# Modulation in plain fp32 on column strips, and a first norm that is turned before its modulation

## The chip, the cores and the metric

The kernel runs on one core of one Trainium2 chip. The metric is the device time of one launch in microseconds (us), the median over several launches. A core has five engines that run their own instruction streams and meet at semaphores: TensorE (PE; its weight loads are listed as PEld), VectorE (DVE), ScalarE (ACT), GpSimd (POOL) and SyncE (SP), which here only issues DMAs.

## What is computed

Two layers of a diffusion trunk over 640 tokens of width 1024 (512 latent tokens, 128 prompt tokens). Every sub-layer is preceded by an RMS norm with a shift and a scale, and followed by a gate, that all come from a conditioning vector. There are two such vectors, `c` for the latent tokens and `c_ctx` for the prompt tokens. Cut to what matters here:

```python
mod  = silu(cond) @ w_mod[layer] + b_mod[layer]      # cond (2, 1024) -> (2, 6 * 1024), for both layers
shift1, scale1, gate1, shift2, scale2, gate2 = split(mod, 6)
h = rmsnorm(x) * norm1_g * (1 + scale1) + shift1     # first norm of layer 0
x = x + gate1 * mixer(h)                             # layer 0: HGRN2 heads and windowed attention
h = rmsnorm(x) * norm2_g * (1 + scale2) + shift2
x = x + gate2 * peer(h)                              # product-key expert retrieval, the "trunk" below
```

`w_mod` is 2 x 1024 x 6144 in fp32, 48 MB in all. The product has only two rows of output, so each weight is read once and used twice.

## The kernel before

The program is four phases in a row. Each ends in a barrier of all engines, after which the next one starts (`phase`, L85).

**mod** (`modulation`, L156). The columns of the modulation are cut in chunks of 512 (`CHUNK`): 24 chunks of 2 MB of weights, laid out as 128 partitions x 8 k-slices x 512. This phase makes the first four (`FIRST`), which are shift and scale of the first norm. fp32 accuracy is got from fp32r products by splitting both factors: ACT copies a chunk rounded to fp32r (`w_hi`, L201), DVE subtracts it from the chunk (`w_lo`, L237), and PE multiplies both with a stationary `cond2` that has the high parts of the two conds in columns 0 and 1 and their low parts in columns 32 and 33 (L267, L271: 8 + 8 matmuls a chunk). DVE adds the rows 0 and 1, and 32 and 33, of the PSUM tile to the bias (L242, L244). ACT also squares the five blocks of 128 tokens for the norm (L206). The rows (scale already times gain) are written to the DRAM scratch `mod_rows` (L185).

**hgrn** (`hgrn`, L278). SP reads the rows back, broadcast to 128 partitions (`AB`, L349), and then loads the first head's weights `wfb` and `wqvg` (L355). The norm (`norm_parts`, L116) makes HY = X * rs * A + B on DVE, two instructions for each block of 128 tokens (L131, L134); PE turns the block (eight transposes, L143); ACT stores it in `HT` (L124), the operand of all projections. POOL meanwhile makes twelve constant tiles (`NCONST`, L393 to L410), for which PE waits. Then four heads follow, the first matmul being L573.

**att** (`attention`, L655). PE projects five blocks (16 matmuls each, L971) from `watt`. Then come 20 steps (`STEPS`, four groups of heads times five blocks), software-pipelined over the engines. In iteration q, DVE scales and masks the logits of step q (L926) and makes the negative maxima (L930, L933), ACT takes the exponentials (L845), PE makes the logits of q + 1 (L1004), the values of q - 2 (L1028) and the transposes of q - 1 (L1038), ACT stores what PE turned (L854) and the output (L858). The order on each engine is written out by hand. The other 20 modulation chunks (`LATER`) are threaded through this phase, one to an iteration, two ahead of q = 0 in the projections: a 2 MB load on SP's queue (L761) into one of two tiles, four half-chunk passes on ACT (L820) and DVE (L869), 16 matmuls on PE (L960), two or three row operations on DVE (`finish`, L877 to L886), and small DMAs on POOL's queue for bias, gain and result (L785, L794, L805).

**trunk** (L2436 is its end) does the expert retrieval of both layers and the odd mixer. It reads `mod_rows` and starts after the barrier that ends att.

Of the kernel before, what the change touches and what calls it, by code (L numbers as in the profile page):

```python
# [102 lines left out]

def norm_parts(sem, pre, X, H, HT, ident, AB, ab_landed, rs, tp):  # L116

    scaled, ready = sem(pre + "scaled"), sem(pre + "h_ready")
    turned, stored = sem(pre + "turned"), sem(pre + "stored")

    def act(eng):
        for b in range(NB):
            eng.wait_ge(turned, b + 1)
            eng.activation(HT[:, :, b * P:(b + 1) * P], tp[b % 2][:, :].rearrange("p (k t) -> p k t", k=KD),  # L124
                           ACT.Copy).then_inc(stored, 1)

    def dve(eng):
        for b in range(NB):
            c = cond_of(b)
            eng.wait_ge(ab_landed[c], 32)  # L130
            eng.scalar_tensor_tensor(out=H[:, b, :], in0=X[:, b, :], scalar=rs[:, b:b + 1],  # L131
                                     in1=AB[:, 0, c, :], op0=ALU.mult, op1=ALU.mult).then_inc(scaled, 1)
            eng.wait_ge(scaled, b + 1)
            eng.tensor_tensor(H[:, b, :], H[:, b, :], AB[:, 1, c, :], ALU.add).then_inc(ready, 1)  # L134

    def pe(eng):
        for b in range(NB):
            eng.wait_ge(ready, b + 1)
            if b >= 2:

                eng.wait_ge(stored, b - 1)
            for k in range(KD):
                last = eng.transpose(tp[b % 2][:, k * P:(k + 1) * P], H[:, b, k * P:(k + 1) * P], ident[:, :])  # L143
            last.then_inc(turned, 1)

    return act, dve, pe, stored, NB

# [3 lines left out]
LO = 32  # L153


def modulation(nc, X, HT, ident, cond2, rs, io):  # L156

    def body(sb, ps, sem):
        condT = sb("condT", [P, KD, 2])
        sgm = sb("sgm", [P, KD, 2])  # L160
        w3 = sb("wmod", [P, 3, KD * CHUNK])
        rows = sb("rows", [2, 2 * D])
        gain = sb("gain", [2, D])
        w = [w3[:, 0, :], w3[:, 1, :], w3[:, 2, :], HT[:, :, :].rearrange("p k t -> p (k t)")[:, 0:KD * CHUNK]]
        w_hi = sb("w_hi", [P, 2, KD * CHUNK], F32R)
        w_lo = sb("w_lo", [P, 2, KD * CHUNK], F32R)
        cond_hi, cond_lo = cond2[:, :, 0:2], cond2[:, :, LO:LO + 2]
        out = [ps(f"modp{i}", CHUNK) for i in range(2)]
        junk = ps("junk", D)
        ss, rt = sb("ss", [P, NB]), sb("rt", [P, NB])  # L170
        squared, rooted, inverted = sem("squared"), sem("rooted"), sem("inverted")
        x_in, cond_in, small_in = sem("x_in"), sem("cond_in"), sem("small_in")
        w_in = [sem(f"wmod_in{i}") for i in range(FIRST)]
        sg_done, silu_done, cond_split = sem("sg_done"), sem("silu_done"), sem("cond_split")
        hi_done, lo_done = sem("hi_done"), sem("lo_done")
        chunk_done, high_added, chunk_read = sem("chunk_done"), sem("high_added"), sem("chunk_read")
        gained, rows_out, ident0, ident1 = sem("gained"), sem("rows_out"), sem("ident0"), sem("ident1")

        with nc.Block() as block:
            @block.sync  # L180
            def _(sp):
                for i in range(FIRST):
                    sp.dma_start(w[i], io["w_mod"][i, :, :]).then_inc(w_in[i], 16)
                sp.wait_ge(gained, 1)
                sp.dma_start(io["mod_rows"].rearrange("(c n) -> c n", c=2)[:, 0:2 * D], rows[:, :]).then_inc(rows_out, 16)  # L185
                sp.wait_ge(rows_out, 16)
# [2350 lines left out]
```

## Time and profile before

| what | value |
|---|---|
| median of 3 runs | 4163.0 us (4159.95 to 4166.7) |
| span of the profiled execution, first to last instruction | 4158.1 us |
| the profiled execution's time beside its span | not recorded apart from it; the median of the runs is 4.9 us over the span |
| PE busy | 3013.1 us (72%) |
| DVE busy | 3132.7 us (75%) |
| ACT busy | 1277.8 us (31%) |
| POOL busy | 1544.2 us (37%) |
| phases mod, hgrn, att, trunk start at | 0, 43.8, 352.3 and 581.2 us |

The span is that of one profiled execution. The starts of the phases are those of their first instructions. A timeline row gives start and duration in us, engine, source line, operation, output and inputs, how many instructions were merged in it, and in brackets the idle time of the engine before it with what ended it.

### The profile page before, as it was taken

What the parts mean: (1) busy time and instruction counts of PE and PEld (TensorE: products, weight loads), DVE (VectorE), ACT (ScalarE), POOL (GpSimd) and SP (SyncE); (2) the same over time, 40 slices, a digit from 0 to 9 for tenths busy, and PEclk for the clock granted to TensorE, in tenths of its full rate; (3) what the DMA queues carried; (4) which work ended last, traced back from release to release, by engine and by line L of the source; (5) the groups of instructions that cost most, each with busy time, mean ns of one, the idle gap of its engine ahead of it and who ended that gap; (6) DMA issues with size and microseconds to landing.
All of it is one profiled execution on the core that took longest, in us unless ns stands there. A gap on an engine that the chain in (4) does not pass through costs nothing.

```text
span 4158.1 us, 46833 instructions
## 1 busy us (share of the span) xinstructions
PE 3013.1 (72%) x15312; PEld 1065.2 (26%) x15312; DVE 3132.7 (75%) x7623; ACT 1277.8 (31%) x2903; POOL 1544.2 (37%) x1356
## 2 busy tenths in 40 slices
PE   6898878766676676766898877767767677666665
PEld 3665443211121111111232321122121212221111
DVE  4334966888888788888676778887878878778776
ACT  4231642221212122223668232142432412123111
POOL 0000103444454544544333334444434344444442
PEclk8999999897887877877999887788878788876776
DMA  4103747999999999999988999999999999999997
GB/s 164 44 29 108 255 166 291 414 426 426 427 425 422 422 412 419 423 418 385 348 300 323 352 356 425 425 421 425 401 419 418 414 423 411 427 417 426 426 426 316
DMA packets 229273, 1494.40 MB, mean 359 GB/s; under 512 B 26394, under 2 KB 49738, under 8 KB 56872
## 3 DMA queue, kind: packets, MB, share of 16 engines
q0 software_dynamic: 185792, 1342.45, 78.4%
q1 hardware_dynamic: 35364, 133.29, 8.5%
q10 hardware_dynamic: 7880, 15.76, 1.0%
q8 instruction: 116, 1.90, 0.2%
q14 instruction: 121, 0.99, 0.1%
HBM read 1488.02 MB, written 3.38 MB: 359 GB/s over the span
## 4 chain that ended last, share of the span: by engine, by line
DMA 24%; DVE 23%; PE 22%; issue 11%; ACT 4%; POOL 1%; DVEq 1%; ACTq 0%; POOLq 0%
DMA trunk_ring<-in_uv,trunk_index 24%; PE trunk_acc L2189 11%; DVE trunk_ring L1856 5%; DVE trunk_diag L1865 3%; PE trunk_qp L2146 2%; PE trunk_qp L2100 2%; PE trunk_qp L2226 1%; DVE trunk_onehot L1827 1%; DVE trunk_onehot L1831 1%; DVE trunk_pick L1834 1%; PE trunk_q L2139 1%; DVE trunk_work L1792 1%; POOL trunk_ring L1349 1%; PE trunk_acc L2226 1%; DVE trunk_besti L1797 1%
## 5 line engine op out<-in xcount | busy, mean ns | idle before, releaser
L2189 PE MATMUL trunk_acc<-trunk_ring,trunk_diag 64*64 64x512 f32 x10240 | 1744.5, 781 | 1013.2 <-DVE trunk_diag L1865 966.6
L1349 POOL DMA_INDIRECT trunk_ring<-in_uv,trunk_index x1280 | 1508.0, 1178 | 2043.5 <-PE trunk_acc L2189 1858.0
L1856 DVE CUSTOM_DVE_ANT_0 trunk_ring<-trunk_ring,HY 128x1024 f32<-128x1024 f32 x1280 | 1563.2, 1222 | 466.8 <-DMA trunk_ring<-in_uv,trunk_index 444.0
L1437 ACT ACTIVATE trunk_acts<-trunk_dots 128x1 f32<-128x1 f32 x1280 | 256.2, 202 | 2293.2 <-DVE trunk_dots L1856 2291.0
L2189 PEld LDWEIGHTS trunk_acc<-trunk_ring,trunk_diag 64*64 64x64 f32 x10240 | 343.8, 157 | 2232.4 <-DVE trunk_diag L1865 1950.0
L1865 DVE TENSOR_SCALAR trunk_diag<-ident,trunk_acts,trunk_gate 128x128 f32<-128x128 f32 x1200 | 413.2, 344 | 62.4 <-ACT trunk_acts L1437 62.1
L2146 PE MATMUL trunk_qp<-HT,trunk_wbuf 128*128 128x512 f32 x448 | 272.5, 692 | 0.0
L1437 ACT ACT_TABLE_LOAD x138 | 177.1, 1283 | 2.4
L1430 ACT ACTIVATE trunk_tmp<-trunk_acc 64x512 f32<-64x512 f32 x264 | 155.5, 589 | 6.5 <-PE trunk_acc L2189 3.7
L2146 PEld LDWEIGHTS trunk_qp<-HT,trunk_wbuf 128*128 128x128 f32 x448 | 72.2, 203 | 207.6 <-issue 207.6
L2100 PE MATMUL trunk_qp<-trunk_ring,HY 128*128 128x512 f32 x224 | 109.5, 627 | 0.0
L1856 DVE DVE_READ_ACCUMULATOR2_ANT trunk_dots<- 128x1 f32 x1280 | 105.5, 82 | 0.0
L419 POOL COPY hgrn_Vm<-hgrn_V 64x640 f32<-64x640 f32 x8 | 5.7, 718 | 266.7 <-ACT hgrn_V L449 266.5
L1419 ACT ACT_TABLE_LOAD x80 | 102.6, 1283 | 1.4
L2139 PEld LDWEIGHTS trunk_q<-HT,trunk_wbuf 128*128 128x128 f32 x768 | 92.7, 198 | 30.3 <-issue 29.0
L2139 PE MATMUL trunk_q<-HT,trunk_wbuf 128*128 128x128 f32 x768 | 97.0, 284 | 2.3 <-ACT HT L1390 2.3
L1789 DVE MAX8 trunk_best<-trunk_sc 128x8 f32<-128x128 f32 x160 | 39.5, 289 | 71.2 <-PE trunk_sc L2163 71.0
L1873 DVE TENSOR_TENSOR trunk_tmp<-trunk_tmp,trunk_G 128x1024 f32<-128x1024 f32 x66 | 80.5, 1220 | 5.8 <-ACT trunk_tmp L1430 5.8
L1875 DVE TENSOR_TENSOR X<-X,trunk_tmp 128x1024 f32<-128x1024 f32 x66 | 80.9, 1225 | 2.3
L573 PE MATMUL hgrn_D<-HT,hgrn_wfb 128*128 128x512 f32 (+1 forms) x256 | 72.9, 444 | 1.1 <-ACT HT L124 1.1
L593 PE MATMUL hgrn_D<-hgrn_wqvg,HT 128*128 128x256 f32 x320 | 69.7, 379 | 0.0
L593 PEld LDWEIGHTS hgrn_D<-hgrn_wqvg,HT 128*128 128x128 f32 x320 | 60.5, 190 | 8.1
(335 smaller groups left out, 3142.9 us busy)
## 6 DMA issues: line engine op xcount, KB each, us to landing
att_wm<-in_w_mod SPq DMA_DIRECT2D x12, 2048.0 KB, 8.1
trunk_wbuf<-in_w_q SPq DMA_DIRECT2D x24, 1024.0 KB, 9.2
trunk_ring<-in_uv,trunk_index POOLq DMA_INDIRECT x1280, 16.4
watt<-in_w_mod SPq DMA_DIRECT2D x8, 2048.0 KB, 8.1
trunk_wbuf<-in_w_lru SPq DMA_DIRECT2D x16, 1024.0 KB, 17.0
trunk_wbuf<-in_w_rg SPq DMA_DIRECT2D x8, 1024.0 KB, 8.8
mod_wmod<-in_w_mod SPq DMA_DIRECT2D x3, 2048.0 KB, 13.8
hgrn_wqvg<-in_w_hgrn_qvg SPq DMA_DIRECT2D x4, 1536.0 KB, 6.3
```

Of the source, the lines that this page charges most:

```text
L593: last = pe.matmul(dst, HT[:, k, b * P:(b + 1) * P], wqvg[:, k, P:3 * P], start=(k == 0), stop=(k == KD - 1))
L1349: pool.indirect_dma_start(ring[:, slot, :], None, uv[:, :], bass.IndirectOffsetOnAxis(ap=index[:, u % 2, s:s + 1], axis=0), element_offset ...
L1419: act.activation(expo[:, :], top[:, :], ACT.Exp, bias=negtop[:, 0:1], accum_out=total[:, 0:1]).then_inc(exp_done, 1)
L1430: last = act.activation(tmp[r * HALF:(r + 1) * HALF, c * 512:(c + 1) * 512], acc[acc_of(u)][c * HALF:(c + 1) * HALF, r * 512:(r + 1) * 512 ...
L1437: act.activation(acts[:, j:j + 1], dots[:, j:j + 1], ACT.Gelu_apprx_tanh).then_inc(act_done, 1)
L1856: dve.tensor_tensor_reduce(u_rows, u_rows, HY[:, b, :], 1.0, 0.0, ALU.mult, ALU.add, dots[:, j:j + 1]).then_inc(dot_done, 1)
L1865: dve.tensor_scalar(diag[:, g % NDIAG, :], ident[:, :], acts[:, j:j + 1], gate[:, u % 2, g % TOPK:g % TOPK + 1], ALU.mult, ALU.mult).then_ ...
L2100: last = pe.matmul(dst[:, lo:lo + 512], HY[:, b, k * P:(k + 1) * P], weights_of(k)[:, lo:lo + 512], start=(k == 0), stop=(k == KD - 1), sk ...
L2139: last = pe.matmul(q0[:, half * P:(half + 1) * P], wq[:, k * 2 * P + half * P:k * 2 * P + (half + 1) * P], HT[:, k, b * P:(b + 1) * P], st ...
L2146: return pe.matmul(qp[:, half * LS:(half + 1) * LS], wq[:, k * 2 * P + half * P:k * 2 * P + (half + 1) * P], HT[:, k, 0:LS], start=(k == 0 ...
L2189: last = pe.matmul(acc[acc_of(u)][c * HALF:(c + 1) * HALF, r * 512:(r + 1) * 512], diag[rows, g % NDIAG, rows], ring[rows, slot, D + c * 5 ...
L2226: last = pe.matmul(psum(i), w[:, k * 2 * P + c * P:k * 2 * P + (c + 1) * P], HT[:, k, tokens], start=(k == 0), stop=(k == KD - 1), skip_gr ...
```

## The change

1. **Plain fp32 on four column strips.** The split in high and low parts goes, with its ACT and DVE passes. PE multiplies fp32 weights directly: `strip_products` spreads the eight k-slices of a chunk over four strips of 32 output partitions (two rounds of four matmuls, each 128 rows x 32 columns). The stationary `condz` is zero but for columns that hold the two conds; a slice that starts q columns further left puts chunk q of a group of four (`QUAD`) in rows q and 4 + q of every strip.
2. **Strips summed once for four chunks.** After four chunks ACT copies the PSUM tile (`part`), and one product with `sel` (ones at equal strip rows) gives eight rows. DVE adds bias and gain on eight rows at once, POOL writes them.
3. **The loads** of the later chunks go to three tiles. Ten chunks are multiplied among the projections, two before the first logits, four in iterations 0 to 3 and four in 5 to 8; none in the other twelve.
4. **The first norm is turned early.** In mod, blocks are scaled by their rs as they land (DVE), turned (PE) and stored raw in `HT` (DVE). The first four chunks are reduced to columns (`reduce`, part as stationary), so that scale and shift are values per partition, and are applied in place to `HT` (DVE for the latent tokens, ACT for the prompt tokens). No trip through DRAM, no broadcast.
5. **The first head's weights** are loaded by SP at the end of mod.

```diff
+def strip_products(pe, out, condz, w, q, r, first, last):
+    for j in range(QUAD):
+        k = r * QUAD + j
+        one = pe.matmul(out[j * STRIP:(j + 1) * STRIP, :], condz[:, k, QUAD - 1 - q:QUAD - 1 - q + STRIP],
+                        w[:, k * CHUNK:(k + 1) * CHUNK], start=first and r == 0, stop=last and r == 1,
+                        skip_group_check=True)
+    return one
...
@@ modulation, SP
-                for i in range(FIRST):
-                    sp.dma_start(w[i], io["w_mod"][i, :, :]).then_inc(w_in[i], 16)
-                sp.wait_ge(gained, 1)
-                sp.dma_start(io["mod_rows"].rearrange("(c n) -> c n", c=2)[:, 0:2 * D], rows[:, :]).then_inc(rows_out, 16)
+                for n, i in enumerate(order):
+                    for r in range(2):
+                        sp.dma_start(w[n][:, r * half:(r + 1) * half], io["w_mod"][i, :, r * half:(r + 1) * half])\
+                            .then_inc(w_in[n][r], 16)
+                sp.dma_start(wfb[:, :, :].rearrange("p k n -> p (k n)"), io["w_hgrn_fb"][0, :, :]).then_inc(head_in, 16)
+                sp.dma_start(wqvg[:, :, :].rearrange("p k n -> p (k n)"), io["w_hgrn_qvg"][0, :, :]).then_inc(head_in, 16)
+                sp.wait_ge(head_in, 32)
@@ modulation, ACT
-                    act.activation(w_hi[:, i % 2, :], w[i], ACT.Copy).then_inc(hi_done, 1)
+                for b in range(NB):
+                    root_mean_square(b)
+                for n in range(2):
+                    copy_part(n)
+                act.wait_ge(columns_done, 2)
+                act.wait_ge(raw_stored, NB)
+                finish_prompt(range(0, QUAD))
+                for n in range(2, FIRST):
+                    copy_part(n)
+                act.wait_ge(columns_done, 4)
+                finish_prompt(range(QUAD, KD))
@@ modulation, DVE
+                def normalise(b):
+                    dve.wait_ge(rooted, b + 1)
+                    dve.reciprocal(rs[:, b:b + 1], rt[:, b:b + 1]).then_inc(inverted, 1)
+                    dve.wait_ge(inverted, b + 1)
+                    dve.tensor_scalar(HY[:, b, :], X[:, b, :], rs[:, b:b + 1], None, ALU.mult).then_inc(scaled, 1)
+                def store_raw(b):
+                    dve.wait_ge(turned, b + 1)
+                    dve.tensor_copy(HT[:, :, b * P:(b + 1) * P], tp[b % 2][:, :].rearrange("p (k t) -> p k t", k=KD)).then_inc(raw_stored, 1)
+                def finish_sample(ks):
+                    for k in ks:
+                        dve.tensor_scalar(HT[:, k, 0:LS], HT[:, k, 0:LS], ABT[:, 1, k, 0:1], ABT[:, 0, k, 0:1], ALU.mult, ALU.add)
@@ hgrn
-        n_act, n_dve, n_pe, h_stored, n_stored = norm_parts(sem, "e_", X, YT, HT, ident, AB, mod_in, rs, [D0, D1])
...
@@ attention, SP
                 def later_chunk(j):
+                    if j >= WM:
+                        sp.wait_ge(used, j - WM + 1)
+                    sp.dma_start(wm[j % WM][:, :], io["w_mod"][FIRST + j, :, :]).then_inc(wm_in[j % WM], 16)
@@ attention, ACT
+                def copy_part(g):
+                    act.wait_ge(used, QUAD * (g + 1))
+                    if g:
+                        act.wait_ge(reduced, g)
+                    act.activation(part[:, :], MO, ACT.Copy).then_inc(parted, 1)
...
-                    if q + 2 + EARLY < LATER:
-                        for p in range(2):
-                            high_half(q + 2 + EARLY, p)
+                    if q in (3, 8):
+                        copy_part(3 if q == 3 else 4)
@@ attention, DVE
-                    if q + 1 + EARLY < LATER:
-                        for p in range(2):
-                            low_half(q + 1 + EARLY, p)
-                    if q + EARLY < LATER:
-                        finish(q + EARLY)
+                    if q in (2, 6, 11):
+                        finish({2: 2, 6: 3, 11: 4}[q])
@@ attention, PE
+                    if b in (2, 4):
+                        reduce(b // 2 - 1)
+                    for j in range(2 * b, 2 * b + 2):
+                        products(j)
...
+                for j in range(2 * NB, 2 * NB + 2):
+                    products(j)
                 logits(0)
                 for q in range(STEPS + 2):
-                    if q + EARLY < LATER:
-                        for p in range(2):
-                            products(q + EARLY, p, True)
                     if q + 1 < STEPS:
                         logits(q + 1)
-                    if q + 1 + EARLY < LATER:
-                        for p in range(2):
-                            products(q + 1 + EARLY, p, False)
+                    if q in (1, 5, 10):
+                        reduce({1: 2, 5: 3, 10: 4}[q])
+                    if q < QUAD:
+                        products(2 * NB + 2 + q)
+                    elif QUAD < q <= 2 * QUAD:
+                        products(2 * NB + 1 + q)
```

How the instructions of PE move, first in the mod phase. Before, PE multiplies a chunk's high and low parts, and the transposes of the norm stand in the next phase:

```order
L267 MATMUL mod_modp1<-mod_w_hi,cond2 34x512 x8
L271 MATMUL mod_modp1<-mod_w_lo,cond2 34x512 x8
L179 UNCONDITIONAL_BRANCH
L562 UNCONDITIONAL_BRANCH
L143 MATMUL hgrn_D0<-ident,HY 128x128 x8
L143 MATMUL hgrn_D1<-ident,HY 128x128 x8
```

With the change, the whole of the mod phase on PE and what follows (the branches are the phase's end):

```order
L116 MATMUL mod_modp0<-mod_wmod,condz 32x512 x8
L291 MATMUL mod_turn0<-ident,HY 128x128 x8
L291 MATMUL mod_turn1<-ident,HY 128x128 x8
L116 MATMUL mod_modp1<-mod_wmod,condz 32x512 x8
L291 MATMUL mod_turn0<-ident,HY 128x128 x8
L291 MATMUL mod_turn1<-ident,HY 128x128 x8
L291 MATMUL mod_turn0<-ident,HY 128x128 x8
L282 MATMUL mod_modr0<-sel,mod_part 128x2 x8
L116 MATMUL mod_modp0<-mod_wmod,condz 32x512 x8
L282 MATMUL mod_modr1<-sel,mod_part 128x2 x4
L116 MATMUL mod_modp1<-watt,condz 32x512 x8
L282 MATMUL mod_modr1<-sel,mod_part 128x2 x4
```

All five turned blocks stand ahead of the third chunk's products, and nothing but the columns and the last reduction follows the fourth chunk.

Then one iteration of the attention steps on PE, q = 3. Before (from the low products of one chunk to the next):

```order
L960 MATMUL att_A<-att_wlo,cond 34x512 x8
L1004 MATMUL att_A<-att_QT 128x128 x2
L960 MATMUL att_A<-att_whi,cond 34x512 x8
L1028 MATMUL att_A<-att_PT,att_VA 64x128 x2
L1028 MATMUL att_A<-att_PT,att_CV 64x128 x2
L1028 MATMUL att_A<-att_PT,att_VA 64x128 x4
L1038 MATMUL att_A<-ident,att_PR 128x128 x8
```

With the change the same iteration, and q = 4, which has no chunk:

```order
L992 MATMUL att_A<-att_QT 128x128 x2
L116 MATMUL att_A<-att_wm,condz 32x512 x8
L1016 MATMUL att_A<-att_PT,att_VA 64x128 x2
L1016 MATMUL att_A<-att_PT,att_CV 64x128 x2
L1016 MATMUL att_A<-att_PT,att_VA 64x128 x4
L1026 MATMUL att_A<-ident,att_PR 128x128 x8
L992 MATMUL att_A<-att_CKT,att_QT 128x128 x2
L992 MATMUL att_A<-att_QT 128x256 x2
L1016 MATMUL att_A<-att_PT,att_VA 64x128 x2
L1016 MATMUL att_A<-att_PT,att_CV 64x128 x2
L1016 MATMUL att_A<-att_PT,att_VA 64x128 x4
L1026 MATMUL att_A<-ident,att_PR 128x128 x6
```

Sixteen fp32r products became eight of plain fp32, and they left the place ahead of the logits.

## Rows read from the trace of the kernel before

**Rows 1.** Windows by stage: us, busy by engine, PE clock, DMA share, GB/s.

```profile
352.30:412.90 60.60, 60.60 (x192) 34.50 (x193) 26.31 (x31) 11.13 (x6) 4.88 (x11) 0.97 0.34 115
422.70:574.20 151.50, 123.01 (x778) 65.49 (x776) 145.78 (x263) 101.62 (x163) 19.24 (x37) 0.93 0.60 211
581.20:4158.10 3576.90, 2541.12 (x12986) 762.61 (x12986) 2815.46 (x7094) 1042.83 (x2576) 1507.98 (x1280) 0.81 0.97 398
```

**Rows 2.** Timeline, start to the first projection of the hgrn phase.

```profile
3.10 1.19 ACTq L194 DMA_DIRECT2D X<-in_x_prompt  x1
...
28.27 3.62 ACT L201 ACTIVATE mod_w_hi<-HT 128x4096 fp32r<-128x4096 f32 x1 [2.67 <-DMA HT<-in_w_mod]
...
43.79 0.63 POOL L393 MEMSET hgrn_reset<- 128x640 f32 x1 [41.70 <-POOLq L104]
...
48.14 0.24 POOL L410 TENSOR_SCALAR_AFFINE_SELECT hgrn_tri<-hgrn_tri 128x64 f32<-128x64 f32 x1
...
64.67 19.68 PE L573 MATMUL hgrn_D<-HT,hgrn_wfb 128*128 128x512 f32 x64 [1.11 <-ACT HT L124]
```

**Rows 3.** DMA, window 15 to 28 us: packets by queue (SP's q1, ACT's q10); issues to landing.

```profile
DMA packets 651, 5.47 MB, mean 421 GB/s; under 512 B 41, under 2 KB 41, under 8 KB 409
q1 hardware_dynamic: 276, 3.97, 71.4%
q10 hardware_dynamic: 375, 1.51, 28.4%
X<-in_x_prompt ACTq DMA_DIRECT2D x1, 512.0 KB, 27.9
```

**Rows 4.** Timeline: end of hgrn, and block projections of attention with one chunk.

```profile
350.52 0.88 DVE L558 TENSOR_SCALAR HY<-hgrn_D,hgrn_gn 128x640 f32 x1 [1.56 <-PE hgrn_D L642]
352.30 22.54 PE L971 MATMUL att_A<-watt,HT 128*128 128x512 f32 x64 [1.96 <-PEq L104]
...
374.49 2.22 PE L960 MATMUL att_A<-att_whi,cond 128*34 128x512 f32 x8
...
378.40 20.80 PE L971 MATMUL att_A<-watt,HT 128*128 128x512 f32 x64
```

**Rows 5.** Timeline, attention: one iteration, with a chunk.

```profile
452.72 1.09 PE L1038 MATMUL att_A<-ident,att_PR 128*128 128x128 f32 x8
...
453.57 2.09 PE L960 MATMUL att_A<-att_wlo,cond 128*34 128x512 f32 x8
...
454.93 3.72 ACT L820 ACTIVATE att_whi<-att_wm 128x2048 fp32r<-128x2048 f32 x2
...
465.20 4.49 DVE L869 TENSOR_TENSOR att_wlo<-watt,att_whi 128x2048 fp32r<-128x2048 f32 x2
...
469.60 0.67 DVE L877 TENSOR_TENSOR att_mrow<-att_A,att_mrow 2x512 f32<-2x512 f32 x1
```

**Rows 6.** Timeline, attention: the last steps, where no chunk is left.

```profile
566.46 0.49 PE L1004 MATMUL att_A<-att_QT 64*128 64x128 f32 x4 [1.92 <-DVE att_ns L933]
567.33 0.69 PE L1028 MATMUL att_A<-att_PT,att_CV 128*64 128x128 f32 x4
...
570.21 0.16 DVE L933 TENSOR_TENSOR att_ns<-att_nm,att_sink 128x2 f32<-128x2 f32 x1
...
574.06 0.16 DVE L933 TENSOR_TENSOR att_ns<-att_nm,att_sink 128x2 f32<-128x2 f32 x1
```

**Rows 7.** Matmuls on part of the array: two timeline rows, one group of the page.

```profile
452.19 0.61 PE L1028 MATMUL att_A<-att_PT,att_VA 128*64 128x128 f32 x8
...
903.72 1.95 PE L2189 MATMUL trunk_acc<-trunk_ring,trunk_diag 64*64 64x512 f32 x16
...
L2189 PEld LDWEIGHTS trunk_acc<-trunk_ring,trunk_diag 64*64 64x64 f32 x10240 | 343.8, 157 | 2232.4 <-DVE trunk_diag L1865 1950.0
```

**Rows 8.** The page's DMA issues: count, size, median us from issue to landing.

```profile
att_wm<-in_w_mod SPq DMA_DIRECT2D x12, 2048.0 KB, 8.1
```

**Rows 9.** Groups by line, first 420 us: busy us, mean ns of one | idle before.

```profile
L486 DVE TENSOR_SCALAR hgrn_Kf<-hgrn_Kf,hgrn_oml 128x640 f32<-128x640 f32 x4 | 2.2, 553 | 15.9 <-ACT hgrn_Kf L432 15.9
```

More of the change, by code:

```diff
@@ L112, in _ @@
                         start = after
[L116 to L146, printed above, removed]
 CHUNK = 512
@@ L160, in body @@
         sgm = sb("sgm", [P, KD, 2])
+        biasT = sb("biasT", [P, 2, KD])
+        gainT = sb("gainT", [P, KD])
+        ABT = sb("ABT", [P, 2, KD, 2])
         w3 = sb("wmod", [P, 3, KD * CHUNK])
[L162 to L167, printed above, removed]
@@ new lines, in body @@
+        tp = [ps(f"turn{i}", D) for i in range(2)]
+        x_in = [sem(f"x_in{b}") for b in range(NB)]
+        cond_in, bias_in, gain_in = sem("cond_in"), sem("bias_in"), sem("gain_in")
+        w_in = [[sem(f"wmod_in{i}_{r}") for r in range(2)] for i in range(FIRST)]
+        head_in = sem("head_in")
+        ident0, ident1, zeroed = sem("ident0"), sem("ident1"), sem("zeroed")
+        sg_done, cond_done, sel_done = sem("sg_done"), sem("cond_done"), sem("sel_done")
+        squared, shifted, rooted, inverted, scaled = (sem(n) for n in ("squared", "shifted", "rooted", "inverted", "scaled"))
@@ new lines, in copy_part, with finish_prompt @@
+                def copy_part(n):
+                    act.wait_ge(chunk_done, n + 1)
+                    if n >= 2:
+                        act.wait_ge(red_done, n - 1)
+                    act.activation(part[:, n % 2, :], out[n % 2][:, :], ACT.Copy).then_inc(part_done, 1)
+                def finish_prompt(ks):
+                    for k in ks:
+                        act.activation(HT[:, k, LS:T], HT[:, k, LS:T], ACT.Identity, scale=ABT[:, 1, k, 1:2],
+                                       bias=ABT[:, 0, k, 1:2])
@@ new lines, in finish_sample @@
+                def finish_sample(ks):
+                    for k in ks:
+                        dve.tensor_scalar(HT[:, k, 0:LS], HT[:, k, 0:LS], ABT[:, 1, k, 0:1], ABT[:, 0, k, 0:1], ALU.mult, ALU.add)
+                normalise(0)
+                for b in range(1, NB):
+                    normalise(b)
+                    store_raw(b - 1)
+                store_raw(NB - 1)
+                dve.wait_ge(bias_in, 16)
+                dve.wait_ge(gain_in, 16)
+                columns(0)
+                columns(1)
@@ new lines, in reduce, with turn @@
+                def reduce(n):
+                    pe.wait_ge(part_done, n + 1)
+                    for f in range(QUAD):
+                        one = pe.matmul(red[n // 2][:, n * ROWS + 2 * f:n * ROWS + 2 * f + 2], part[:, n % 2, f * P:(f + 1) * P],
+                                        sel[:, 0:2 * QUAD:QUAD], start=True, stop=True, skip_group_check=True)
+                    one.then_inc(red_done, 1)
+                def turn(b):
+                    pe.wait_ge(scaled, b + 1)
+                    if b >= 2:
+                        pe.wait_ge(raw_stored, b - 1)
+                    for k in range(KD):
+                        one = pe.transpose(tp[b % 2][:, k * P:(k + 1) * P], HY[:, b, k * P:(k + 1) * P], ident[:, :])
+                    one.then_inc(turned, 1)
@@ L275, in modulation, with hgrn @@
+                pe.wait_ge(cond_done, 2)
+                pe.wait_ge(sel_done, 1)
+                products(0)
+                for b in range(2):
+                    turn(b)
+                products(1)
+                for b in range(2, NB):
+                    turn(b)
+                reduce(0)
+                reduce(1)
+                products(2)
+                reduce(2)
+                products(3)
+                reduce(3)
     phase(nc, "mod", body)
-def hgrn(nc, X, HT, YT, watt, ident, rs, io):
+def hgrn(nc, HT, YT, wfb, wqvg, watt, ident, io):
```

359 lines of the change are left out of this document (151 added, 208 removed).

## Prediction

> **What bounds the kernel now.** I first cut the span into its phases by windows. The trunk holds 3576.9 of 4158.1 us at a DMA share of 0.97 [rows 1]. The change touches nothing in it, and it starts after a barrier, so whatever is won or lost before 581.2 us arrives at the end whole. The question is how long mod, hgrn and att take.
>
> Then the timeline. The first projection of hgrn starts at 64.67 us [rows 2]. Up to there PE does little: four chunks are split and multiplied, the rows go to DRAM and return, and the norm is scaled and turned block by block. In attention, the 20 steps take from 422.7 to 574.2 us, and DVE is busy 145.8 of these 151.5 us [rows 1]. So DVE bounds them, and its largest item is not attention: a chunk costs it 4.49 us for the low parts and 2 x 0.67 us for the row operations [rows 5], 5.8 us in all. Where the chunks have run out, consecutive maxima stand 3.85 us apart [rows 6]; the last two of the 19 intervals are like that, so the other 17 last (151.5 - 7.8) / 17 = 8.5 us each. ACT loses 3.72 us a chunk as well [rows 5].
>
> **First phase and norm.** The new order needs all bytes it loads and no more. Today 11.0 MB (four chunks of 2.10 MB, X with 2.62 MB) have landed at 3.10 + 27.9 = 31.0 us [rows 2, 3]. The first head's 2.62 MB are now behind them on SP's queue, at 421 GB/s [rows 3] 6.2 us more: 37.2 us. The other end is the arithmetic. The fourth chunk lands between 28.3 us [rows 2] and 31.0; behind it stand its products (1.9, below), a copy and a reduction (some 2 us together), and four scalings of 512 columns on DVE, 4 x 0.45 by 553 ns for 640 [rows 9], in all 6 us: 34 to 37. The two ends nearly meet; I take 37.2. The barrier costs 0.9 us (351.40 to 352.30) [rows 4]. Then POOL's constants are no longer covered: today they are made from 43.79 to 48.38 [rows 2] while the norm runs, and PE waits for them; now they stand alone, 4.6 us. So PE projects from 42.7 us instead of 64.67: **-22.0**. Everything that the norm did after the barrier (scale, shift, turn, store) lies under the loads now. The four heads keep their length.
>
> **What a chunk costs PE now.** Sixteen matmul instructions as before (an fp32 product is two in the trace), of 512 columns. On the full array 32 of 512 and 32 of 256 columns take 20.80 us [rows 4], so one of 512 takes 0.433 us, and sixteen one after another 6.9 us: the upper end. The lower end is four at a time. The trace has no 128 x 32 tiles. The nearest are the trunk's 64*64 tiles: four tiles at work, sixteen instructions in 1.95 us [rows 7], a fourth of 6.9 and little over. That has two tiles side by side and two on top of each other. Side by side alone stand the 128*64 tiles of the values: eight instructions of 128 columns from 452.19 to 452.72, 0.066 us each [rows 7, 5], against 0.108 (0.433 / 4) one by one. So side-by-side tiles overlap, in pairs at least. I take 1.9 us and keep 6.9.
> The Trainium skill (TensorE: Matmul & The Clock Gate, section on packing small matmuls by row and column tiling) gives 2.38 times for three column tiles. By that efficiency a chunk would be 2.2 us and the sum below 6 us less gain. The same section says that a weight load overlaps matmuls in flight only where the row group differs, which here it never does. That is a part of the first rival below, at a price of its own.
>
> **Projections.** The five blocks keep their 52.8 us. Before, two chunks stood among them, 3.9 us each (374.49 to 378.40) [rows 4]; now ten of 1.9 and two reductions of 0.87 (two instructions of 512): 20.7 for 7.8, **+12.9**. Loads don't hold them: two chunks per 14 us of PE, two times 2.1 MB at 421 GB/s being 10 us [rows 3].
>
> **Up to the first maxima.** Transposes and stores stay. Two chunks (3.8) instead of one's high half (2.0) stand ahead of the first logits: **+2**. The second of the two is loaded only when the ninth is used, 6 us earlier, which the transposes cover.
>
> **The 19 intervals between maxima.** Eleven without a chunk: 3.7 us (3.85 in the rows, the narrow blocks a little less) [rows 6]. Eight with one: PE has logits 0.87, values 1.02, transposes 0.85 [rows 5 to 7] and the chunk 1.9, in all 4.65, and waits a little within; 5.0. Three groups add a reduction, ACT's copy and one or two operations on DVE, about 1 us each. 11 x 3.7 + 8 x 5.0 + 3 = 83.7. From first to last maxima it was 151.5. **-67.8**. What is late next is no longer DVE but the ring of maxima, exponentials, transposes, store. The loads are its neighbour: eight chunks at 421 GB/s want 5.0 us each, just the step, with three tiles in flight.
> ACT issues the bias and gain DMAs at the start, under the first block; the last group is finished in iteration 11, so POOL's writes are long done at the barrier. Both cost nothing.
>
> **Sum.** -22.0 + 12.9 + 2 - 67.8 = -74.9. The profiled execution spans 4158.1 us, the median of the runs is 4.9 above it. 4158.1 - 74.9 + 4.9 = **4088 us**.
>
> **Rivals.**
> *Pairs only, or weight loads in the open* (0.15). Four strips that run two at a time make 6.9 / 2 = 3.45 us a chunk. Sixteen weight loads that stand between the matmuls come to much the same: 0.157 each with 64 columns [rows 7], say 0.1 with 32, 1.9 + 1.6 = 3.5. Twenty chunks add 1.6 each, 32, and the first phase 2: 4122. For it: nothing in the trace runs four side by side. Against it: 64*64 tiles, whose loads share row groups too, run at the full rate [rows 7].
> *Strips one after another* (0.05), the other side. A chunk costs 6.9, 5.0 more, twenty times: +100; in the first phase 20 us more on PE, of which some 12 show. 4088 + 112 = 4200, slower than today. It decides from a chunk of about 5.5 us on. Against it stand the side-by-side pairs.
> *The loads bind* (0.08). One load alone takes 8.1 us [rows 8]. If three in flight didn't share that latency, the eight product steps would be 8.1 instead of 5.0: +25, 4113.
> *The early norm is late* (0.10). Between 15 and 28 us X gets only 28% of the bytes [rows 3], since SP's packets are larger (3.97 MB in 276, ACT's 1.51 in 375). If the last block landed as late as now (31.0), then square, scale, turn and store of it stand ahead of chunks three and four on PE, about 9 us more: 4097. Half-chunk transfers should give X 40% and let it land near 20 us.
> *The forecast* (0.62), by itself 4075 to 4102: the lower end with product steps of 4.4 and plain ones of 3.5 (-7) and some trunk variation, the upper one with 2.2 us a chunk and PE's clock down while it waits.
>
> **How the numbers follow.** The range reaches from 4073 to 4124: it takes in forecast, late norm, loads and most of the pair case and leaves out the serial strips. A measurement of this kernel can tell some 8 us, 0.2%, from no change. Only serial strips are slower, and a chunk between 4.5 and 6 us would be level: faster 0.94, same 0.02, slower 0.04.
>
> **What would show it.** In the changed profile, sixteen strip instructions in about 1.9 us; if they take 3.5 or 6.9, a rival holds. The first projection near 42.7 us, with POOL's constants as what PE waits for. Maxima 5 us apart in iterations 0 to 3 and 5 to 8, under 4 elsewhere. Attention from about 330 to 506 us. PE idle for DMA at the products would be the load case. The trunk as long as before, 3577 us; if it were not, the sum's first premise would be wrong.

## The result and the profile after

| | us, median | runs | profiled execution: span | granted clock |
|---|---|---|---|---|
| before | 4161.48 (4154.7 to 4166.7) | 4 | 4158.1 | 0.830 |
| changed | 4136.27 (4131.27 to 4141.72) | 4 | 4133.1 | 0.827 |

The ratio is 0.994, with a 95% interval of 0.9925 to 0.9954: 25 us faster. The forecast was 4088, and its range ended at 4124. So the change pays, and by a third of what was forecast. Where the other 50 us are is told by the windows, cut at the same events as in [rows 1]: attention up to its first maxima, the 19 intervals between the maxima, the trunk.

```profile
339.48:426.70 87.22, 82.98 (x390) 40.35 (x390) 13.99 (x33) 7.42 (x12) 4.62 (x8) 0.97 0.82 323
426.70:504.09 77.39, 65.53 (x638) 39.56 (x638) 47.13 (x191) 43.21 (x131) 3.10 (x6) 0.98 0.46 190
511.19:4133.10 3621.91, 2551.65 (x12986) 764.91 (x12986) 2818.78 (x7094) 1042.46 (x2576) 1505.07 (x1280) 0.81 0.97 393
```

The intervals shrank from 151.5 to 77.4 us; DVE is busy 47.1 us in them instead of 145.8. The trunk has the same instructions on every engine as in [rows 1] (12986, 12986, 7094, 2576, 1280), the same DMA share of 0.97, and yet 3621.9 us instead of 3576.9. Its rate is 393 GB/s instead of 398. It starts at 511.19 us, with the instruction below; before, the same one stood at 581.17.

```profile
511.19 2.15 SPq L1260 DMA_DIRECT2D trunk_ring<-in_w_out  x4
```

So 70.0 us were won ahead of the trunk, and 45.0 were lost in it. By events, with the timeline:

| stretch | before | changed | difference | forecast |
|---|---|---|---|---|
| start to first projection of hgrn | 64.67 | 50.44 | -14.2 | -22.0 |
| heads, to the first product of attention | 287.6 | 289.0 | +1.4 | 0 |
| to the first maxima | 70.4 | 87.2 | +16.8 | +14.9 |
| 19 intervals | 151.5 | 77.4 | -74.1 | -67.8 |
| last maxima to the trunk | 7.0 | 7.1 | +0.1 | 0 |
| trunk | 3576.9 | 3621.9 | +45.0 | 0 |

**The first phase**, answering to [rows 2]: PE, ACT, DVE and POOL from the fourth turned block on, in the timeline.

```profile
24.66 1.09 PE L291 MATMUL mod_turn<-ident,HY 128*128 128x128 f32 x8 [1.88 <-DVE HY L227]
28.46 1.97 PE L291 MATMUL mod_turn<-ident,HY 128*128 128x128 f32 x8 [2.71 <-DVE HY L227]
30.22 3.41 PE L282 MATMUL mod_modr<-sel,mod_part 128*128 128x2 f32 x16
33.56 3.64 PE L116 MATMUL mod_modp<-mod_wmod,condz 128*32 128x512 f32 x16
37.92 1.05 PE L282 MATMUL mod_modr<-sel,mod_part 128*128 128x2 f32 x8 [0.72 <-ACT mod_part L185]
38.90 1.92 PE L116 MATMUL mod_modp<-watt,condz 128*32 128x512 f32 x16
41.55 1.05 PE L282 MATMUL mod_modr<-sel,mod_part 128*128 128x2 f32 x8 [0.72 <-ACT mod_part L185]
...
25.80 1.06 ACT L175 ACTIVATE HY<-X 128x1024 f32<-128x1024 f32 x1 [2.18 <-DMA X<-in_x_prompt]
27.44 1.08 ACT L185 ACTIVATE mod_part<-mod_modp 128x512 f32<-128x512 f32 x2
...
43.11 1.92 DVE L249 TENSOR_SCALAR HT<-HT,mod_ABT 128x512 f32<-128x512 f32 x4
45.78 0.63 POOL L418 MEMSET hgrn_reset<- 128x640 f32 x1 [43.42 <-POOLq L92]
50.14 0.24 POOL L435 TENSOR_SCALAR_AFFINE_SELECT hgrn_tri<-hgrn_tri 128x64 f32<-128x64 f32 x1
```

The last X block came at 25.8 us. Two orders held back work whose operands were there. On ACT the copies of the summed strips of chunks one and two stand behind all five row scales (27.44), though PE had multiplied both chunks by 21.8. On PE all five turned blocks and two reductions stand ahead of chunk three: it landed at 25.6 (issued at 4.2, 21.4 us to landing) and began at 33.56; chunk four landed at 30.7 (5.2 and 25.5) and began at 38.90. And PE ran the last transposes, the reductions and chunk three at half speed (3.64 us for 16 instructions, where chunk four takes 1.92). The last load, the first head's weights, landed at 38.0 us; the work of the phase ended at 45.0. Behind the barrier stand POOL's constants, 45.78 to 50.38, as forecast.

**A chunk on PE**, in attention: 16 in 1.92 us. **The intervals**, answering to [rows 6]: DVE's maxima, the first ones with a chunk, the last ones without.

```profile
352.70 1.92 PE L116 MATMUL att_A<-att_wm,condz 128*32 128x512 f32 x16
...
433.25 0.16 DVE L919 TENSOR_TENSOR att_ns<-att_nm,att_sink 128x2 f32<-128x2 f32 x1
439.27 0.16 DVE L919 TENSOR_TENSOR att_ns<-att_nm,att_sink 128x2 f32<-128x2 f32 x1
444.77 0.16 DVE L919 TENSOR_TENSOR att_ns<-att_nm,att_sink 128x2 f32<-128x2 f32 x1
...
497.83 0.16 DVE L919 TENSOR_TENSOR att_ns<-att_nm,att_sink 128x2 f32<-128x2 f32 x1
500.95 0.16 DVE L919 TENSOR_TENSOR att_ns<-att_nm,att_sink 128x2 f32<-128x2 f32 x1
504.09 0.16 DVE L919 TENSOR_TENSOR att_ns<-att_nm,att_sink 128x2 f32<-128x2 f32 x1
```

**The trunk.** The page's group of DVE's dot products over the gathered rows, first of before, then of the changed kernel: busy the same, but the idle time ahead of them that a gather ends has grown by 58 us.

```profile
L1856 DVE CUSTOM_DVE_ANT_0 trunk_ring<-trunk_ring,HY 128x1024 f32<-128x1024 f32 x1280 | 1563.2, 1222 | 466.8 <-DMA trunk_ring<-in_uv,trunk_index 444.0 <-DVE trunk_besti L1797 18.6 <-issue 0.6
```

```profile
L1849 DVE CUSTOM_DVE_ANT_0 trunk_ring<-trunk_ring,HY 128x1024 f32<-128x1024 f32 x1280 | 1562.5, 1222 | 525.3 <-DMA trunk_ring<-in_uv,trunk_index 501.8 <-DVE trunk_besti L1790 18.3 <-issue 1.4
```

The loss is spread over the whole trunk. Windows of 300 us at the same distance from its start, before and then changed (the last two columns are the DMA share and GB/s):

```profile
881.17:1181.17 300.00, 202.84 (x1075) 51.56 (x1078) 249.78 (x640) 68.99 (x188) 143.00 (x116) 0.81 1.01 426
1481.17:1781.17 300.00, 205.59 (x1100) 53.70 (x1096) 245.69 (x629) 63.69 (x179) 144.90 (x119) 0.83 1.01 422
```

```profile
811.19:1111.19 300.00, 199.98 (x1068) 50.20 (x1067) 245.77 (x632) 67.09 (x184) 139.66 (x115) 0.82 1.01 420
1411.19:1711.19 300.00, 208.55 (x1092) 54.46 (x1084) 241.96 (x615) 63.46 (x178) 143.28 (x117) 0.80 1.01 411
```

The queues are as full and carry less. So each packet takes longer; a packet is one row of 8192 B that a gather brings. The DMA records of the gathers (163,840 packets of 8192 B) say so: before, 158,080 of them took exactly 309 ns, the mean is 317.1; in the changed kernel 43,302 took 309, 53,327 took 312, 18,229 took 319, and the mean is 321.7. Over 16 engines, 163,840 x 4.6 ns / 16 = 47 us, enough for the whole loss of 45.

### The profile page after: what moved, and what is told of

The parts are those of the page before. It is cut to its first block, busy times and chain, and to the rows that moved or that the text cites. A ratio compares the mean times of both kernels' runs of the same rounds, so it can differ in the third digit from the quotient of the medians.

```text
span 4133.1 us, 46698 instructions
## 1 busy us (share of the span) xinstructions
PE 2979.7 (72%) x15354; PEld 1043.3 (25%) x15354; DVE 3001.9 (73%) x7553; ACT 1195.8 (29%) x2879; POOL 1524.1 (37%) x1322
## 4 chain that ended last, share of the span: by engine, by line
DMA 27%; DVE 23%; PE 21%; issue 11%; ACT 4%; POOL 1%; DVEq 1%; ACTq 0%; POOLq 0%
DMA trunk_ring<-in_uv,trunk_index 27%; PE trunk_acc L2182 11%; DVE trunk_ring L1849 5%; DVE trunk_diag L1858 3%; PE trunk_qp L2139 2%; PE trunk_qp L2093 2%; PE trunk_q L2132 1%; PE trunk_qp L2219 1%; DVE trunk_onehot L1820 1%; DVE trunk_onehot L1824 1%; DVE trunk_pick L1827 1%; DVE trunk_work L1785 1%; PE trunk_acc L2219 1%; DVE trunk_besti L1790 1%; PE trunk_sc L2156 1%
## 5 line engine op out<-in xcount | busy, mean ns | idle before, releaser
L594 PE MATMUL hgrn_D<-HT,wfb 128*128 128x512 f32 (+1 forms) x256 | 73.0, 444 | 7.8 <-POOL hgrn_tri L435 7.8
L614 PE MATMUL hgrn_D<-wqvg,HT 128*128 128x256 f32 x320 | 69.7, 379 | 0.0
L614 PEld LDWEIGHTS hgrn_D<-wqvg,HT 128*128 128x128 f32 x320 | 60.5, 190 | 8.0
## 6 DMA issues: line engine op xcount, KB each, us to landing
att_wm<-in_w_mod SPq DMA_DIRECT2D x20, 2048.0 KB, 11.2
```

The source lines that it names most:

```text
L614: last = pe.matmul(dst, HT[:, k, b * P:(b + 1) * P], wqvg[:, k, P:3 * P], start=(k == 0), stop=(k == KD - 1))
```

## The experiments

What differs for the gathers is not in the diff as a line. They write `trunk_ring`, a buffer of ten slots that is laid behind `X`, `ident`, `iota16`, `HY` and `HT`. The change drops two small tensors between `iota16` and `HY`, `cond2` and `rs0`, 1088 and 256 B per partition. With that, the ring's first byte in each partition moves from 79872, a multiple of 512, to 78528, which is 192 behind one. A slot of the ring is 8192 B, so every slot moves alike. That was the first theory; its rival was that the two new inputs had moved the gathered table in DRAM.

**Moving the buffer.** Each kernel is the changed one (or the one before) with an unused tensor ahead of `HY`:

```diff
+        ctx.enter_context(nc.sbuf_tensor("pad", [P, 80], F32))
         HY = ctx.enter_context(nc.sbuf_tensor("HY", [P, NB, D], F32))
```

80 columns are 320 B (a_ring_512), 16 are 64 B (a_ring_256), 48 in the kernel before are 192 B (b_ring_192).

> The changed kernel with 320 unused bytes per partition allocated ahead of HY, so that the trunk's gather ring starts at a multiple of 512 bytes of its partition, as in the kernel before; nothing else differs. In the changed kernel it starts 192 bytes past one. Theory (alignment of the ring slows every gathered packet): the median 8192-byte packet goes from 312 back to 309 ns, the trunk from 3622 to 3577 us, the whole to about 4091 us, ratio to before 0.983. Rival (something else made the trunk longer: the earlier start, the two new inputs in DRAM): no change, about 4136, ratio 0.994.

> The changed kernel with 64 unused bytes ahead of HY: the ring starts 256 bytes past a multiple of 512. If it is 256 bytes that the transfers want, this is as fast as a_ring_512, about 4091 us; if 512, it stays near 4136; if the cost grows with the odd part, it lies between.

> The kernel before with 192 unused bytes ahead of HY, so that its ring starts 192 bytes past a multiple of 512, as in the changed kernel. Alignment theory: slower than before by 45 us, about 4207, ratio 1.011, all of it in the trunk. Rival: as before, ratio 1.000.

The rival, the kernel before with two unused inputs of the new ones' sizes:

> The kernel before with the two small inputs that the change adds, b_modT and norm1_gT, declared and unused, so that the tables behind them may lie elsewhere in DRAM. Alignment theory: as before, ratio 1.000. Rival (place of the expert table in DRAM): slower by 45 us, ratio 1.011.

Then two places that are no multiple of 256 (128 and 192 B of padding):

> The changed kernel with 128 B of padding ahead of HY, so that the ring of the gathers starts at byte 78656 of its partition: 64 behind a multiple of 256. Theory (a ring off a multiple of 256 costs about 1.2%, whatever the rest): the time stays with the changed kernel's, about 4136 us (4128 to 4142), the packets of 8192 B above 315 ns in the mean. Rival (only some residues, such as the 192 behind 512 of the changed kernel, are slow): about 4093 us.

> The changed kernel with 192 B of padding ahead of HY: the ring starts at byte 78720, 128 behind a multiple of 256. If a multiple of 256 is what counts, this is as slow as the changed kernel, about 4136 us; if a multiple of 128 is enough, 4093 us, as with the ring at a multiple of 256 or 512.

All these moved `HY`, `HT` and the whole of the trunk's data with the ring. So the last two move the ring alone:

```diff
+        sb("pad_ahead", [P, 80])
         ring = sb("ring", [P, RING, 2 * D])
+        sb("pad_behind", [P, 48])
```

> The padded kernels so far moved HY, HT and everything of the trunk along with the ring. Here 320 B stand directly ahead of the ring and 192 B directly behind it: the ring alone goes to a multiple of 512, all else stays where the changed kernel has it, at 192 behind one. If the ring's place is what counts, the time is 4093 us (4090 to 4098). If it is the place of another tensor (HY, HT, the weights' buffers, the operands of PE and DVE), it stays at 4136 us.

> The counterpart: HY, HT and the rest of the trunk at multiples of 512 as in the kernel with 320 B of padding, the ring alone 192 behind one. If the ring's place is what counts, the time is about 4136 us (4130 to 4142); if another tensor's, 4093 us. A time between the two, here and in the other run, would share it out between the ring and the rest.

| kernel | ring starts, B behind a multiple of 256 | `HY` and `HT` start, B behind a multiple of 512 | us, median (runs) | to before, 95% | mean of a packet, ns |
|---|---|---|---|---|---|
| before | 0 | 0 | 4161.5 (4) | | 317.1 |
| changed | 192 | 192 | 4136.3 (4) | 0.9925 to 0.9954 | 321.7 |
| a_ring_512 | 0 | 0 | 4093.2 (5) | 0.9824 to 0.9851 | 317.2 |
| a_ring_256 | 0 | 256 | 4093.5 (4) | 0.9824 to 0.9854 | 317.1 |
| a_ring_64 | 64 | 320 | 4139.2 (4) | 0.9927 to 0.9958 | 321.3 |
| a_ring_128 | 128 | 384 | 4137.0 (4) | 0.9921 to 0.9952 | 321.5 |
| ring_on | 0 | 192 | 4093.0 (4) | 0.9821 to 0.9853 | 317.2 |
| ring_off | 192 | 0 | 4133.2 (4) | 0.9914 to 0.9948 | 321.1 |
| b_ring_192 | 192 | 192 | 4209.5 (4) | 1.01 to 1.0131 | 321.5 |
| b_two_inputs | 0 | 0 | 4162.0 (10) | 0.9992 to 1.001 | 317.3 |

The theory holds in every row. The ring's own place decides, a multiple of 256 is enough, and of the three distances tried (64, 128 and 192 B) none is better than another. The kernel before loses 48 us by 192 B of padding, as the changed kernel wins 43 by losing its offset. The rival falls: the new inputs cost nothing, and a_ring_512 and ring_on have them and are fast. Windows over the trunk of the changed kernel with the ring at a multiple of 512, and of the kernel before with it off:

```profile
512.07:4091.50 3579.43, 2539.42 (x12986) 761.67 (x12986) 2814.52 (x7094) 1042.67 (x2576) 1499.79 (x1280) 0.82 0.97 398
```

```profile
580.82:4208.50 3627.68, 2560.99 (x12986) 763.89 (x12986) 2817.74 (x7094) 1043.19 (x2576) 1506.01 (x1280) 0.81 0.97 392
```

With the ring alone moved back (ring_on), the dot products' idle time for gathers is 438.2 us, under the 444.0 of before:

```profile
L1851 DVE CUSTOM_DVE_ANT_0 trunk_ring<-trunk_ring,HY 128x1024 f32<-128x1024 f32 x1280 | 1563.6, 1223 | 460.5 <-DMA trunk_ring<-in_uv,trunk_index 438.2 <-DVE trunk_besti L1792 18.5
```

The Trainium skill (DMA: Bandwidth & Descriptors, section on how a descriptor splits into AXI transactions) says that a descriptor (one piece of a transfer, here a row) that starts at a multiple of 256 B is cut into transactions of 256 B. One that starts elsewhere begins with a transaction from the boundary below its start, whose unused bytes still cost beats of 32 B. The boundary of 256 is what the runs show too. By that rule, as an estimate, 8192 B would need 33 transactions instead of 32, and 262 beats instead of 256 with a start 192 B behind the boundary (2.3%), but only 258 (0.8%) with one 64 B behind. The measured packets don't follow it: they are 1.4 to 1.5% longer at 192 B (321.5 and 321.7 by 317.1) and 1.3% at 64 B (321.3). The page also speaks of reads, while here the side that moved is the one written. Why the price is this high, and the same for every distance, stays open.

**The strips.** Is it the four strips side by side that make a chunk cheap, or only that the split is gone? All eight k-slices are sent to the first strip; weights, loads and waits stay, and copy and sum read the first 32 partitions only.

```diff
-        one = pe.matmul(out[j * STRIP:(j + 1) * STRIP, :], condz[:, k, QUAD - 1 - q:QUAD - 1 - q + STRIP],
-                        w[:, k * CHUNK:(k + 1) * CHUNK], start=first and r == 0, stop=last and r == 1,
+        one = pe.matmul(out[0:STRIP, :], condz[:, k, QUAD - 1 - q:QUAD - 1 - q + STRIP],
+                        w[:, k * CHUNK:(k + 1) * CHUNK], start=first and k == 0, stop=last and k == KD - 1,
```

> With the ring at a multiple of 512, and all products of a chunk on the first strip of 32 columns, so that none can run beside one of another strip; weights, waits, transfers and the summing product stay. Theory (the strips run side by side, and that is what makes a chunk of 16 products 1.9 us instead of 6.9): a chunk of 16 takes about 6.9 us, the 19 intervals of the attention go from 77 to about 170 us, its first maxima come some 20 us later, the first phase some 10 us later: about 4093 + 120 = 4210 us (4180 to 4230). Rival (the side-by-side running is not the cause, the plain fp32 form without the split into parts is): 4093 to 4100 us.

Measured: 4190.87 us (4 runs), ratio to before 1.0052 to 1.0083: 98 us above a_ring_512, slower than the kernel before, and inside the expected 4180 to 4230. A chunk in the timeline, and the windows up to the first maxima and between them:

```profile
511.06 7.05 PE L116 MATMUL att_A<-att_wm,condz 128*32 128x512 f32 x16
```

```profile
344.47:492.10 147.63, 144.72 (x390) 55.13 (x390) 14.01 (x34) 7.39 (x12) 4.64 (x8) 0.98 0.57 206
492.10:606.00 113.90, 104.91 (x638) 48.37 (x638) 47.14 (x191) 43.19 (x130) 3.11 (x6) 1.00 0.30 109
```

Side by side is worth 7.05 - 1.92 = 5.13 us a chunk, a factor of 3.7. The theory holds; how the expectation shared it out does not. Twelve of the twenty chunks stand ahead of the first maxima, and that stretch grew by 60.4 us (147.6 against 87.2; 12 x 5.13 = 61.6), while the eight in the intervals cost 36.5 (113.9 against 77.4; 8 x 5.13 = 41, less what the waits there took up). I had expected 93 and 20. In the first phase, PE projects at 57.34 instead of 50.10, 7 us later and not 10.

**The first phase.** Two edits, on the changed kernel with its ring at a multiple of 512 (4093.2 us). In one, ACT copies the first parts as soon as three blocks are scaled, and PE turns blocks between the chunks:

```diff
@@ ACT
-                for b in range(4):
+                for b in range(3):
                     root_mean_square(b)
-                for n in range(2):
-                    copy_part(n)
+                copy_part(0)
+                root_mean_square(3)
+                copy_part(1)
+                root_mean_square(4)
+                copy_part(2)
+                copy_part(3)
...
-                for n in range(2, FIRST):
-                    copy_part(n)
@@ PE: products(2) and products(3) stay where they are between these
-                for b in range(2):
-                    turn(b)
+                turn(0)
+                turn(1)
...
-                for b in range(2, NB):
-                    turn(b)
+                turn(2)
                 reduce(0)
-                reduce(1)
...
+                turn(3)
+                reduce(1)
+                turn(4)
```

In the other, PE's `pe.wait_ge(consts, NCONST)` in hgrn goes from ahead of the first projections to behind the first two.

> With the ring at a multiple of 512; in the first phase the parts' copies on ACT stand behind the third to fifth row scales instead of behind all of them, PE turns and sums them between the chunks, and PE waits for the constants of the next stage only behind the first two projections. Theory (the order on ACT and PE, and the exposed constants, cost the 8 us by which the first projection came later than forecast): the first phase ends near 38 to 39 us instead of 45.0, PE projects at about 40 to 41 instead of 50.4, and the time is 4082 us (4080 to 4086) against 4093. Rival (the X blocks, 3.8 us apart, or the last chunk's landing set it): at most 3 us are won, 4090 us or more.

> The ring at a multiple of 512 and only PE's wait for the next stage's constants put behind its first two projections. If the constants were exposed by themselves (4.6 us between the start of that stage and the last constant), PE projects at about 46.6 instead of 50.4 and the time is 4089 us (4087 to 4091) against 4093. Rival: the projections' own wait behind it, for the first state or the weights, ends as late, and the time stays at 4093. With the order of the first phase alone (the other run) at 4085, the two would make the 16 us that both gave against 4093.

> The ring at a multiple of 512 and only the order of the first phase changed: the parts' copies on ACT behind the third to fifth row scales, PE turning and summing between the chunks. If the order was what kept the first phase until 45.0, it ends near 38 to 39, and the time is 4093 less what both edits gave and the other run did not: 4082 to 4086 us. Rival: without the other edit the constants hide the gain, 4090 us or more, and the two only pay together.

| kernel | first phase ends | PE projects | trunk starts | us, median of 5 | to before, 95% |
|---|---|---|---|---|---|
| a_ring_512 | 45.5 | 50.10 | 512.07 | 4093.2 | 0.9824 to 0.9851 |
| consts_behind | 49.0 | 49.35 | 508.00 | 4087.9 | 0.9808 to 0.9835 |
| order_of_norm | 38.8 | 43.47 | 503.29 | 4080.8 | 0.9793 to 0.9819 |
| both_edits | 39.6 | 39.89 | 499.28 | 4077.3 | 0.9783 to 0.981 |

"Ends" is POOL's first instruction of hgrn. The order pays: 6.6 us at the first projection, 8.8 at the trunk, 12.4 in the medians; the last is more than the 7 to 11 I expected. The constants pay too, 5.3 in the medians as against 4 expected. PE's first projection did not come at the expected 46.6, though, but at 49.35, since in the profiled execution of that kernel the phase ended 3.5 us later than in a_ring_512, its fourth chunk at half clock (3.64 us) where the other's ran at full (1.92). Put on top of the order, where no such thing disturbs, the constants give 3.6 us at the first projection (43.47 to 39.89), 4.0 at the trunk and 3.5 in the medians. The profiles and the medians of these kernels differ by 1 to 4 us, and the intervals of the ratios are 5 us wide to either side, so the share of each edit is known to some 3 us at best. Together they won 12.8 us at the trunk and 15.9 in the medians, to 4077.3, more than the expected 4080 to 4086. The forecast's end of the phase, 37.2 + 0.9 = 38.1, is met to 1.5 us (39.6): with the work no longer late, the loads end the phase. In both_edits:

```profile
23.39 0.95 PE L284 MATMUL mod_modr<-sel,mod_part 128*128 128x2 f32 x8
24.27 1.06 PE L116 MATMUL mod_modp<-mod_wmod,condz 128*32 128x512 f32 x8
25.92 1.07 PE L116 MATMUL mod_modp<-mod_wmod,condz 128*32 128x512 f32 x8 [0.58 <-DMA mod_wmod<-in_w_mod]
26.91 1.09 PE L293 MATMUL mod_turn<-ident,HY 128*128 128x128 f32 x8
...
30.66 1.92 PE L116 MATMUL mod_modp<-watt,condz 128*32 128x512 f32 x16
33.30 1.05 PE L284 MATMUL mod_modr<-sel,mod_part 128*128 128x2 f32 x8 [0.72 <-ACT mod_part L185]
39.89 10.33 PE L596 MATMUL hgrn_D<-HT,wfb 128*128 128x512 f32 x19 [5.53 <-SPq L378]
```

Chunk four begins at 30.66 instead of 38.90, while its second half is landing (at 31.0: issued at 5.3, 25.7 us to landing). At the end PE is idle for 5.5 us until SP lets the phase end, and SP waits for the first head's weights, which landed at 38.6. Part of the gain goes with the clock: how much, no run separates. Windows of 20 to 30 and 30 to 38 us, with PE's busy time behind the length and the granted clock third from the end, of the changed kernel and of both_edits:

```profile
20.00:30.00 10.00, 5.41 (x39) 3.45 (x32) 6.03 (x9) 4.20 (x10) 0.00 (x0) 0.88 1.03 419
30.00:38.00 8.00, 7.28 (x35) 4.22 (x34) 3.54 (x8) 2.25 (x5) 0.00 (x0) 0.51 0.75 313
```

```profile
20.00:30.00 10.00, 9.36 (x75) 5.45 (x67) 6.17 (x10) 4.93 (x13) 0.00 (x0) 1.00 1.02 415
30.00:38.00 8.00, 3.64 (x31) 2.03 (x30) 5.85 (x15) 3.78 (x9) 0.00 (x0) 0.84 0.76 315
```

In the changed kernel PE idled 4.6 us of the first window for scaled blocks, and the clock stood at its lower level (0.51, that is 1.2 GHz) through most of the second, just when the late work came. In the other, PE was busy 9.4 us of the first window at the full 2.4 GHz (1.00), chunk three took 2.1 us in its two halves instead of 3.64, and the clock fell only in the second window (0.84), behind chunk four's 1.92 us.

The version with both edits and the ring at a multiple of 512, 4077.3 us, is the fastest of all: 59 us under the changed kernel, 84 under the one before.

## Why the prediction was wrong, and where it was right

**The step that failed is the first premise**: "The change touches nothing in it [...] so whatever is won or lost before 581.2 us arrives at the end whole." It touches no instruction of the trunk, and the counts of [rows 1] are unchanged. It does touch where the trunk's buffer lies. By itself that made +45 us where the sum had 0 (3576.9 to 3621.9), and it is nine tenths of the miss of 48. With the ring put back, the trunk takes 3579.4 us, and the same change 4093.2, 5 above the forecast and well in its range. That it comes so near is in part luck: a first phase 7.8 us and a stretch to the first maxima 1.9 us too long stand against intervals 6.3 us too short. The trunk's DMA share of 0.97 had said that any price on a transfer would show whole. I read it as a reason why the trunk would stay the same, and didn't ask what sets the length of one packet.

**First phase, -22.0: -14.2 measured.** The landing of the last load was right (37.2 forecast, 38.0 measured), and so were the barrier and the 4.6 us of exposed constants. The bound by arithmetic, "34 to 37", was wrong. Its 6 us behind the start of chunk four came (38.90 to 45.03), and so did the landing (30.7), but it left out what stands ahead of that chunk on ACT and PE in program order, 8 us. By its mechanism this is the rival of the late norm, though not by its condition. That rival gave 9 us; 7.8 came, and the order alone won back 6.6 (50.10 to 43.47 at the first projection). It had X's last block at 31.0, and the forecast itself at 20; it landed at 25.8. The forecast of 40% of the bytes for X was too high, but the share did rise. Between 4 and 26 us X's queue moved 1.58 of 9.33 MB before (17%) and moves 2.63 of 9.14 MB now (29%); the 28% of [rows 3] is of a later stretch, 15 to 28 us, alone. The same window before and then changed:

```profile
DMA packets 1047, 9.33 MB, mean 424 GB/s; under 512 B 191, under 2 KB 191, under 8 KB 572
q1 hardware_dynamic: 521, 7.75, 82.4%
q10 hardware_dynamic: 526, 1.58, 17.9%
```

```profile
DMA packets 1781, 9.14 MB, mean 415 GB/s; under 512 B 347, under 2 KB 347, under 8 KB 987
q1 hardware_dynamic: 890, 6.50, 71.1%
q10 hardware_dynamic: 891, 2.63, 30.0%
```

**A chunk of 1.9 us: right**, 1.92. The rival of pairs or of weight loads in the open (3.5 us) falls, and so does the serial one; the latter was then built, with the ring at a multiple of 512, and its 6.9 us (7.05) and its total (4200 forecast, 4190.9 measured) were right. The Trainium skill (TensorE: Matmul & The Clock Gate, section on packing small matmuls) has a weight load overlap matmuls in flight only where the row group differs. Read by that line alone, the measurement disagrees: sixteen weight loads of 105 to 112 ns in attention, all of one row group, lay under the matmuls, since one after another they alone would fill 1.7 of the 1.92 us. The section also names loads into a background weight buffer as ones that are pulled ahead of matmuls in flight; whether these are such loads, no run tells. The same section has a factor of 2.38 for three column tiles, 0.79 of three; four column strips gave 3.7, 0.92 of four.

**Up to the first maxima, +14.9: +16.8.** Right to 2 us. PE waits once for a chunk's load there, 1.3 us:

```profile
355.96 1.92 PE L116 MATMUL att_A<-att_wm,condz 128*32 128x512 f32 x16 [1.34 <-DMA att_wm<-in_w_mod]
```

In all of attention such waits are 4.2 us (the waits of PE, with their number and the longest one):

```profile
PE att_A L992 <- DVE att_ns L919: 9.2, 10, 1.8
PE att_A L116 <- DMA att_wm<-in_w_mod: 4.2, 4, 1.3
PE att_A L1016 <- ACT att_PT L846: 3.7, 7, 1.1
```

So the rival of the binding loads (25 us) falls too. One load takes 11.2 us (median) instead of 8.1 [rows 8], with three in flight, but they come one behind the other closely enough.

**The intervals, -67.8: -74.1.** The mechanism was right: without the split on DVE the ring of maxima, exponentials and transposes is what is left, the largest wait of the three above. The last five steps, all without a chunk, take 3.1 to 3.5 us, not 3.7; the 3.85 of [rows 6] came from the last steps of the old order. Steps with a chunk were put at 5.0 and take 3.2 to 6.0; in the two of 6.0 and 5.5 us above (from 433.25 to 444.77), PE waited for the chunk's load:

```profile
437.74 1.92 PE L116 MATMUL att_A<-att_wm,condz 128*32 128x512 f32 x16 [1.25 <-DMA att_wm<-in_w_mod]
...
442.87 1.92 PE L116 MATMUL att_A<-att_wm,condz 128*32 128x512 f32 x16 [0.95 <-DMA att_wm<-in_w_mod]
```

## What to carry to other kernels

When a change adds or drops a buffer, look where every buffer behind it now starts, above all the one that the bounding transfers write; put that one at a multiple of 256 B by hand. "The code of this stage is unchanged" is no premise for "its time is unchanged": ask what one unit of the bounding resource costs and what that depends on. And where a landing time and a chain of arithmetic meet, walk each engine's program order, not only the work that depends on the last load.

## What was not expected of the hardware

- A gather of 8192 B per row into a buffer that starts at a multiple of 256 B takes 309 ns a packet (158,080 of 163,840 the same, mean 317.1). When the buffer starts 64, 128 or 192 B behind one, most take 309 to 319, and the mean is 4 to 4.6 ns longer. On a stage with a DMA share of 0.97 that is 1.1 to 1.3% of the stage, 40 to 48 us here.
- Four strips of 128 x 32 in plain fp32, side by side in the columns alone, run at 0.12 us an instruction of 512 columns (16 in 1.92 us), against 0.44 on one strip (16 in 7.05 us).
- Two DMA queues share the engines neither evenly nor by packet size alone. With SP's packets of 16 KB, ACT's queue with its packets of 4 KB moved 17% of the bytes between 4 and 26 us (12% up to 15 us, 28% from there to 28 us); with SP's packets of 8 KB it moves 29% in the same window. What share of this is the packets', and what that of cutting X's loads by block, no run separates.
